# A new interleaving of the attention and state-space stage, with its table work and the last expert block reordered

**Trace summary.** How to read it: one execution, slowest core, us unless ns; L and a number is a source line. 1 busy time by engine, 2 the same in 40 slices (tenths; PEclk the granted TensorE clock), 3 DMA queues, 4 the chain that set the end, 5 groups by cost and what they waited for, 6 DMA issues and landing times.

```text
span 1839.9 us, 22629 instructions
## 1 busy us (share of the span) xinstructions
PE 1747.6 (95%) x8525; PEld 1164.2 (63%) x8525; DVE 1030.9 (56%) x1783; ACT 662.9 (36%) x1171; POOL 100.2 (5%) x101
## 2 busy tenths in 40 slices
PE   7998999999999999999999999989979989999997
PEld 6887877777788877777777555555644434443332
DVE  4988655555579885555576997743553222222223
ACT  5554555444456445555454321221311111111111
POOL 1000000000000000000000500300001000000101
PEclk9999999999999999999999999999989999999999
DMA  7544543435555444443556443323679999999997
GB/s 248 164 149 117 161 117 121 127 115 160 153 172 171 144 152 128 117 128 114 153 157 179 147 143 109 109 92 89 232 309 396 420 419 421 420 419 420 418 420 305
DMA packets 131708, 392.66 MB, mean 213 GB/s; under 512 B 15772, under 2 KB 17584, under 8 KB 107024
## 3 DMA queue, kind: packets, MB, share of 16 engines
q1 hardware_dynamic: 126752, 386.65, 59.8%
q0 software_dynamic: 4848, 4.56, 0.8%
HBM read 387.74 MB, written 11.08 MB: 217 GB/s over the span
## 4 chain that ended last, share of the span: by engine, by line
PE 73%; DVE 16%; DMA 4%; ACT 4%; issue 3%; SPq 0%; POOL 0%; DVEq 0%; ACTq 0%; POOLq 0%
PE bank L1182 13%; PE bank L727 11%; PE bank L729 11%; PE bank L728 11%; PE bank L1199 6%; PE bank L782 5%; DVE r L1292 3%; DVE w_lo L1292 3%; DVE r L1298 3%; PE bank L858 2%; PE bank L695 2%; PE bank L1164 2%; DMA r<-in_w_up 2%; DMA r<-in_w_gate 1%; DVE spare L1292 1%
## 5 line engine op out<-in xcount | busy, mean ns | idle before, releaser
L1292 DVE TENSOR_TENSOR w_lo<-w_raw,w_hi 128x1024 fp32r<-128x1024 f32 x282 | 340.4, 1219 | 235.1 <-ACT w_hi L2306 234.3
L2306 ACT CAST w_hi<-w_raw 128x1024 fp32r<-128x1024 f32 x282 | 294.8, 1050 | 185.4 <-PE bank L729 167.7
L727 PE MATMUL bank<-w_hi,h_hi 128*128 128x512 f32 x800 | 327.0, 409 | 13.5 <-DVE w_lo L1292 13.5
L729 PE MATMUL bank<-w_hi,h_lo 128*128 128x512 f32 x800 | 316.3, 395 | 0.0
L728 PE MATMUL bank<-w_lo,h_hi 128*128 128x512 f32 x800 | 315.2, 394 | 0.0
L727 PEld LDWEIGHTS bank<-w_hi,h_hi 128*128 128x128 f32 x800 | 152.6, 191 | 50.0 <-issue 14.0
L729 PEld LDWEIGHTS bank<-w_hi,h_lo 128*128 128x128 f32 x800 | 152.0, 190 | 33.8
L728 PEld LDWEIGHTS bank<-w_lo,h_hi 128*128 128x128 f32 x800 | 152.8, 191 | 29.4
L782 PE MATMUL bank<-w_raw,h_all 128*128 128x512 f32 (+1 forms) x320 | 142.7, 600 | 1.1 <-DVE h_all L1292 1.1
L2480 ACT ACTIVATE r<-bank,small 128x256 f32<-128x256 f32 (+1 forms) x152 | 64.2, 427 | 209.1 <-DVE small L1295 209.1
L1182 PE MATMUL bank<-r,window 128*64 128x512 f32 (+2 forms) x424 | 114.1, 603 | 5.2 <-DMA r<-in_w_gate 3.4
(11 more groups left out here) (366 smaller groups left out, 2464.6 us busy)
## 6 DMA issues: line engine op xcount, KB each, us to landing
w_raw<-in_w_in SPq DMA_DIRECT2D x236, 512.0 KB, 3.7
r<-in_w_gate SPq DMA_DIRECT2D x25, 1024.0 KB, 20.9
w_raw<-in_w_proj SPq DMA_DIRECT2D x48, 512.0 KB, 3.7
r<-in_w_up SPq DMA_DIRECT2D x21, 1024.0 KB, 24.9
r<-in_w_down SPq DMA_DIRECT2D x20, 1024.0 KB, 21.7
spare<-in_w_down SPq DMA_DIRECT2D x17, 1024.0 KB, 24.5
spare<-in_w_gate SPq DMA_DIRECT2D x15, 1024.0 KB, 19.7
spare<-in_w_up SPq DMA_DIRECT2D x14, 1024.0 KB, 21.7
```

Of the source, the lines that this page charges most:

```text
L727: e.matmul(out_, sh, mh, start=first, stop=False, skip_group_check=shared)
L729: return e.matmul(out_, sl, mh, start=False, stop=last, skip_group_check=shared)
L1292: o.did(v.tensor_tensor(out_, a, b, op), sem, value)
L2306: a.copy(halves(n)[0], raw_of(n)).then_inc(w_hi, 1)
```

**Starting point.**

| | us |
|---|---|
| median of 3 runs | 1841.78 |
| lowest to highest | 1840.66 to 1841.79 |
| the profiled execution | 1841.79 |
| its span in the trace | 1839.9 |
| PE busy | 1747.6 (95%) |
| DVE busy | 1030.9 (56%) |
| ACT busy | 662.9 (36%) |

**Reference program.**

```python
def hybrid_layer(x, mem, positions, ...):
    h = rms_norm_2(x, g_mix)
    proj = h @ w_in
    u_ssm, q, k, v, qi, ki, wi, qm, gates = jnp.split(proj, offs, axis=-1)
    # q, k, qi, ki: norms and rope; qm, km: norms; km, vm = rms_norm_2(mem) @ w_mem_kv
    y_ssm = s5_branch(u_ssm, ...)              # complex scan over the tokens, gelu, gate (w_glu)
    y_dsa = dsa_branch(q, k, v, qi, ki, wi, positions)   # top 64 keys of each token, then softmax, 8 heads of 64
    y_mem = memory_branch(qm, km, vm)          # softmax over the memory, 4 heads of 128
    g_s, g_d, g_m = jnp.split(jax.nn.sigmoid(gates), N_BRANCHES, axis=-1)
    merged = g_s * (y_ssm @ w_up_ssm) + g_d * (y_dsa @ w_up_dsa) + g_m * (y_mem @ w_up_mem)
    x = x + merged @ w_out
    x = x + hier_moe(rms_norm_2(x, g_ffn), ...)          # 32 experts, 2 for each token
    return x
```

**Change tried.** Five things move; the matmuls, activations and vector operations are the same ones, on the same data.

- BRAID has another order, with two entries fewer. Generators lose a `yield` each: `memory` on all four engines, the gate part of `ssm`.
- VectorE's `table` is cut in two; the sums and roundings of the first half now run ahead of `dense(e2["kmv"])` and of `do_split(e2["h"])`, the rest behind them.
- ScalarE runs the whole first table ahead of the split and the projection of u, and the whole second table inside the projection of u (after 2 of its 4 pieces). Before it ran one pass of the first table there and the others inside `ssm`.
- TensorE's scores of the memory attention turn through four PSUM banks (4, 5, 2, 3) in place of two (4, 5), and the gate product takes its banks from the ring of 4, 5, 6 in place of 2, 3.
- In the last expert block the down product of the block before it comes behind the up product, as in the other blocks, in place of between gate and up. `step_of` follows.

```diff
--- before.py
+++ after.py
@@ -88,9 +88,9 @@
 BRIDGE = [6, 3, 2, 1]
 
 
-BRAID = [("S", 3), ("S", 3), ("S", 2), ("S", 0), ("C", 5), ("C", 0), ("S", 1), ("C", 0), ("C", 7), ("S", 1), ("C", 1), ("C", 1), ("C", 1),
-         ("S", 1), ("C", 0), ("C", 1), ("M", 1), ("C", 0), ("C", 1), ("S", 1), ("M", 1), ("C", 1), ("C", 1), ("C", 0), ("M", 1), ("S", 1),
-         ("M", 2), ("S", 0), ("M", 1), ("S", 0), ("M", 1), ("S", 0), ("M", 1), ("M", 0), ("M", 0)]
+BRAID = [("S", 3), ("S", 3), ("S", 2), ("S", 0), ("C", 5), ("C", 0), ("S", 1), ("C", 0), ("C", 7), ("S", 1), ("C", 1), ("C", 1), ("C", 0),
+         ("S", 2), ("C", 0), ("C", 1), ("M", 2), ("C", 0), ("C", 1), ("S", 2), ("C", 0), ("C", 1), ("C", 0), ("M", 1), ("S", 1),
+         ("M", 1), ("S", 0), ("M", 1), ("M", 1), ("M", 1), ("S", 0), ("M", 1), ("M", 0)]
 
 
 UNITS, UNITS_DSA, UNITS_MEM = ([(t, h) for t in range(T) for h in range(0, n, 2)] for n in (HEADS, 8, 4))
@@ -556,9 +556,8 @@
         def step_of(x, kind, j):
 
             if kind == "down":
-                return first_step(x + 1) + (0 if x + 1 == BLOCKS else 2 if x + 1 == BLOCKS - 1 else 4) + j
-            late = 2 if kind == "up" and x == BLOCKS - 1 else 0
-            return first_step(x) + 2 * ("gate", "up").index(kind) + j + late
+                return first_step(x + 1) + (4 if x + 1 < BLOCKS else 0) + j
+            return first_step(x) + 2 * ("gate", "up").index(kind) + j
 
         PLACES = ([spare[4][:, :]] + [R[i][:, :] for i in (6, 8, 9, 10, 7)] + [spare[i][:, :] for i in (1, 2, 3, 5)]
                   + [w_raw[:, i * 2 * D:(i + 1) * 2 * D] for i in range(3)] + [spare[0][:, :], y_flat[:, :], h_flat[:, :], R[3][:, :]])
@@ -1036,7 +1035,6 @@
 
             def memory():
                 yield
-                yield
                 e.wait_ge(heads_ready, 2)
                 transposes(("qTm",), blocks_of(qm3, 4))
                 transposes(("kTm",), blocks_of(kmv[:, :, 0:CH], 4))
@@ -1046,7 +1044,7 @@
                 def products(h, t, dst, alone):
                     return e.matmul(dst, qT_m[:, h, t * P:(t + 1) * P], kT_m[:, h, :], start=True, stop=alone)
                 yield from attention("mem", UNITS_MEM, 4, 128, lambda t: S, products, (), lambda h, b: kmv[:, b, CH + h * 128:CH + (h + 1) * 128],
-                                     [R[9][:, 0:CH], R[9][:, CH:2 * CH]], [R[9][:, 2 * CH:3 * CH], R[9][:, 3 * CH:4 * CH]])
+                                     [R[9][:, 0:CH], R[9][:, CH:2 * CH]], [R[9][:, 2 * CH:3 * CH], R[9][:, 3 * CH:4 * CH]], Banks([4, 5, 2, 3]))
 
             def ssm():
                 await_drained((("u2", 0), 1))
@@ -1086,12 +1084,11 @@
                 e.wait_ge(in_glu, 16)
                 w = R[0][:, :].rearrange("p (k n) -> p k n", k=4)
                 for k in range(0, 4, 2):
-                    b, bank = take(ssm_banks, ("glu", k))
+                    b, bank = take(work, ("glu", k))
                     for j in range(2):
                         for kk in range(4):
                             done = e.matmul(bank[:, j * S:(j + 1) * S], w[:, kk, (k + j) * P:(k + j + 1) * P], ysT[:, kk, :], start=(kk == 0), stop=(kk == 3))
                     done.then_inc(full[b], 1)
-                yield
                 yield
 
             def turn_quarter(q):
@@ -1216,12 +1213,9 @@
                     if x:
                         turn_hidden(x - 1)
                     inner(x, "gate", 1)
-                    if x == BLOCKS - 1:
-                        outer(x - 1, 0)
-                        outer(x - 1, 1)
                     inner(x, "up", 0)
                     inner(x, "up", 1)
-                    if 0 < x < BLOCKS - 1:
+                    if x:
                         outer(x - 1, 0)
                         outer(x - 1, 1)
                     if x == 3:
@@ -1764,6 +1758,11 @@
 
             def table(half):
 
+                table_sums(half)
+                table_turns(half)
+
+            def table_sums(half):
+
                 a16, b1 = (by_k(R[8][:, 0:512], 2 * ST)[:, i * ST + 8 * half:i * ST + 8 * half + 8, :] for i in range(2))
                 turn, whole = (R[i + half][:, :] for i in (2, 0))
                 for i in range(2):
@@ -1774,6 +1773,10 @@
                 for i in range(2):
                     ts(whole[:, i * D:(i + 1) * D], turn[:, i * D:(i + 1) * D], ROUND, None, ADD)
                 o.prev()
+
+            def table_turns(half):
+
+                turn, whole = (R[i + half][:, :] for i in (2, 0))
                 for i in range(2):
                     cols = slice(i * D, (i + 1) * D)
                     stt(turn[:, cols], whole[:, cols], ROUND, turn[:, cols], SUB, SUB, turns_made)
@@ -2262,9 +2263,10 @@
             normalize(x3, normed2)
             feed(n_piece[0] + AHEAD + 4)
             turns()
+            table_sums(0)
             run(dense(e2["kmv"]))
             do_split(e2["h"])
-            table(0)
+            table_turns(0)
             table(1)
             run(dense(e2["u"]))
             causal()
@@ -2577,14 +2576,11 @@
 
             def ssm():
                 copy_blocks(("uT",), uT, 4)
-                run(first_table)
-                yield
-                yield from table(1)
-                yield from idle(5)
+                yield
+                yield from idle(8)
                 g1 = gelu_tmp
                 a.wait_ge(gelu_in, 1)
                 a.activation(g1, g1, ACT.Tanh, scale=0.5 * 2.0 * (2.0 / np.pi) ** 0.5).then_inc(gelu_tanh, 1)
-                yield
                 yield
                 for k in (0, 2):
                     b, bank = await_full(("glu", k))
@@ -2714,10 +2710,9 @@
             rms_factor(x3, normed2)
             feed(n_piece[0] + AHEAD + 4)
             run(dense(e2["kmv"]))
-            first_table = table(0)
-            next(first_table)
+            run(table(0))
             do_split(e2["h"])
-            run(dense(e2["u"]))
+            weave(dense(e2["u"]), table(1), n_pieces(e2["u"]), [2], 2)
             braid(dense(e2["side"]), S=ssm(), C=sparse(), M=memory())
             run(dense(e2["state"]))
             weave(dense(e2["last"]), bridge(), n_pieces(e2["last"]), BRIDGE)
@@ -2923,7 +2917,7 @@
                 load_b(k)
                 load_c(k)
             run(dense(e2["u"]))
-            braid(dense(e2["side"]), S=ssm(), C=idle(14), M=idle(9))
+            braid(dense(e2["side"]), S=ssm(), C=idle(14), M=idle(8))
             run(dense(e2["state"]))
             def bridge():
                 s.wait_ge(states_ready, 4)
```

**Predicted.** The prediction took the attention and state-space stage, bound by TensorE's fixed instruction order, to move the end one for one, ahead of the weight-streaming expert stage. It summed +7 -3.5 -0.5 = +3 us to 1845 us, range 1836 to 1853.

**Outcome.**

| | before, us | after, us |
|---|---|---|
| median of 4 runs | 1841.22 | 1854.35 |
| lowest to highest | 1837.41 to 1841.79 | 1853.40 to 1855.28 |
| the profiled execution | 1841.79 | 1852.42 |
| its span | 1839.9 | 1850.6 |

What follows compares the result with a forecast made beforehand.

Steps and rivals of the forecast that it cites:

- a loss of 7 us at the tables: Attention and state-space stage: TensorE falls about 11 us behind at its start, gets back some, about 7 us stay lost.
- the term that was counted as a gain: Attention part: new interleaving, four score banks and joined memory-branch steps can only remove stalls, taken as 3.5 us won.
- The stage's loss moves the end one for one: Attention and state-space stage: the expert stage cannot start before routing is known, so any change ahead moves the end equally.
- VectorE's sums moved ahead delay the projection of u by 4.2 us: Stage start: sums of 3.8 and 2.9 us precede h_all's scaling, 2.4 us idle covers part; dense work starts 4.2 us later.
- ScalarE's second table ahead of the last copy of u2: Stage start: the copy moves to about 1049 us, TensorE's transposes follow near 1049.3, leaving TensorE about 11 us behind.
- The wait for the rotated queries gives back 3.6 us and some 1 us of clock, and 7 us stay: After the tables: TensorE regains this 3.6 us wait and some 1 us of clock, leaving about 7 us lost.
- The new interleaving, banks and joined steps win 3.5 us: Attention part: they can only remove stalls, about 10 us in all, of which 3.5 us is taken as won.
- The last block's reordering wins 0.5 us: Last expert block: a copy then hides behind matmuls, winning about 0.5 us.
- The prediction's strongest way to the other side: Attention stalls and lost clock, 14 us, nearly all go, early loss hidden: near 1834 us; chance 0.25 for faster overall.

**Why the prediction had the direction right and its size and main source wrong.**

The time went from 1841.22 to 1854.35 us, ratio 1.0077. The prediction said slower, 1845 us with a range up to 1853 us; the measured time lies above the range, and the loss is not where it was forecast. That the direction came out right is in part luck: the forecast rested on a loss of 7 us at the tables, of which about half was there, and most of the loss came from the term that was counted as a gain.

**The main cause.** The new order of the interleaved steps costs 9.4 us of the 14 us that the ratio makes of 1841 us: with the order and its dropped yields alone the kernel took 1850.86 us against 1840.08 us (ratio 1.0051, 1.0032 to 1.0070), and the time from the first scores of the sparse attention to the products of the state-space branch grew from 127.1 to 136.9 us. The largest part in the traces is the end of the list, which alone made this stretch 6.2 us longer and the kernel 0.24% slower (0.10 to 0.38%): it puts the tanh of the gelu ahead of the last exponentials and the copy of y_all in ScalarE's list, and that tanh waits 6.3 us for VectorE, with TensorE's next products behind it. Of the 6.2 us 3.7 us are TensorE's longer waits there and 2.5 us its slower matmuls behind them. In the trace of the kernel after, the same wait:

```profile
1245.72 1.06 ACT L2583 ACTIVATE spare<-spare 128x1024 f32<-128x1024 f32 x1 [6.27 <-DVE spare L1286]
...
1248.04 1.09 ACT L2340 COPY y_all<-bank 128x512 f32<-128x512 f32 x2
1249.18 5.79 PE L781 MATMUL bank<-w_raw,y_all 128*128 128x512 f32 x8 [5.10 <-ACT y_all L2340]
```

Point by point:

- *The stage's loss moves the end one for one.* Right. TensorE reached the state-space products 11.2 us late and the span ended 10.7 us late.
- *VectorE's sums moved ahead delay the projection of u by 4.2 us.* Mis-sized, it was 1.3 us: from TensorE's transposes to the projection it took 4.53 us in place of 3.24 us, with a new wait of 1.27 us. The price of the sums, 6.7 us, was read at a place where GpSimd worked too. Ahead of the split GpSimd was at rest (0.00 us busy from 1010 to 1020 us) and they took 3.7 us, of which VectorE's 2.5 us of idle time covered the larger part. The Trainium skill, page "SBUF — State Buffer", section "SBUF: two separate sides", says that VectorE and GpSimd share one port pair by an exclusive lock, which a VectorE operation with two SBUF inputs contends for with a GpSimd operation that reads SBUF; by that rule such an operation takes longer beside GpSimd, and the trace agrees: two 128x1024 additions took 2.36 us without it and 4.26 us with it in the kernel after.
- *ScalarE's second table ahead of the last copy of u2, a part of the projected state-space input, puts TensorE about 11 us behind.* The mechanism was right, the size was not. TensorE stalled 5.8 us at the copy in place of 0.7 us, and with 2.4 us of slower matmuls behind the stall the interleaving started 7.4 us late, counted from the start of the projection of u. VectorE began the rest of the tables at 1023.0 us and not at 1027.4 us (2.9 us of that is the term above, the rest that this execution was ahead), and took 13.5 us for it and not 15 us, so ScalarE came to the copy at 1042.3 us and not at 1049 us.
- *The wait for the rotated queries gives back 3.6 us and some 1 us of clock, and 7 us stay.* There 5.4 us came back: the wait went, one of 1.0 us came near it, and the two groups of matmuls behind it took 3.9 us in place of 6.6 us. So 2.0 us of the 7.4 us were left at the first scores. With the table edits alone, 8.3 us late at the start became 4.1 us at the first scores, and the whole kernel was 0.22% slower (0.05 to 0.40%), about 4.0 us. With the 1.3 us of the sums the tables cost 3.3 us in the trace of the kernel after and 5.4 us in that with the table edits alone, where 7 were forecast.
- *The new interleaving, banks and joined steps win 3.5 us.* This is the step that failed, by its sign: the stretch lost 9.3 us. The prediction took the stalls of the kernel before as a stock of about 10 us of which a new order can only take away, and never walked through the new list to see who comes behind whom. The stalls went from 11.2 to 17.9 us. The 3.6 us for a probability copy did shrink, to 1.4 us, but joining the norms of the memory branch made a longer block on VectorE, which gave one of 3.8 us (5.4 us with that edit alone, 2.0 us net), a piece of the projection moved behind a state-space step gave one of 3.3 us (0.9 us net with that edit alone), and the end of the list the 5.1 us shown above. The 2.7 us ahead of the gate product stayed to the tenth, as they wait for VectorE's gelu. No gain of the four banks was seen: with the old banks put back in the kernel after, the waits were 15.8 us and the ratio 1.0081 (1.0052 to 1.0109) against 1.0077, an interval too wide to tell a gain of 1 or 2 us.
- *The last block's reordering wins 0.5 us.* Neither shown nor refuted: from the first transposes of hidden rows within that block to the start of the last additions the kernel before took 1834.71 - 1815.38 = 19.33 us and the kernel after 1845.04 - 1826.05 = 18.99 us. But the same stretch took 19.12 to 19.81 us in the five other traces with the old block and 19.49 us in the other trace with the new one, so a gain of 0.3 to 0.5 us is within the scatter. It wasn't run alone.

```profile
1815.38 0.94 PE L1164 MATMUL bank<-consts,r 128*128 128x128 f32 x4
...
1834.71 2.48 DVE L1292 TENSOR_TENSOR x<-x,bank 128x512 f32<-128x512 f32 x4 [1.55 <-PE bank L1241]
```

Those two lines are of the kernel before; the kernel after has:

```profile
1826.05 1.03 PE L1161 MATMUL bank<-consts,r 128*128 128x128 f32 x4
...
1845.04 2.48 DVE L1286 TENSOR_TENSOR x<-x,bank 128x512 f32<-128x512 f32 x4 [1.39 <-PE bank L1235]
```

The prediction's strongest way to the other side, 1834 us, was also added up wrongly: 14 us won from the 1841.8 us of before with the early loss hidden is 1828 us, and 1834 us comes out only if the early loss of 7 us stays.

What stays open: the medians differ by 13.1 us and the profiled spans by 10.7 us. 1.45 us of the gap is that the profiled execution of the kernel after was ahead by that much before the change reached TensorE. That execution of the kernel after took 1852.42 us, less than any of its four timed runs, and where the others lose the rest is not known. No run moved the copy of y_all back ahead of the tanh in the kernel after, so that this alone would win the time back is argued and not shown. In the traces of kernels that have the same instructions up to there, the projection of u started anywhere between 1020.5 and 1029.0 us, so differences of a few us between single executions say nothing; the stretches between two marks within one trace repeated far better (127.13 us both in the kernel before and with the table edits alone).

**What to carry to other kernels.**

An order in which engines walk one list is judged by walking through it: for each instruction that TensorE waits for, look at what stands ahead of it in its own engine's list and what that waits for in turn. A small copy that TensorE needs should not stand behind an activation that waits for a third engine; exponentials and a 1 us copy behind such a tanh cost 6.2 us in the trace here, while a stall of 3.35 us that only moved work cost 0.9 us. A late start of several us can vanish in a wait that lies ahead, so sum delays against the waits on the path and not by themselves, and read the price of a VectorE operation at a place where GpSimd does what it will do there.

**What the runs showed of the hardware.**

The price of a stall on TensorE is more than the stall. The profile's granted clock (the number behind POOL) in two stretches of the kernel after, the first with the 5.77 us stall, the second behind the 5.10 us stall:

```profile
1040.00:1050.00 10.00, 6.42 (x19) 4.83 (x20) 0.75 (x3) 4.02 (x5) 3.87 (x3) 0.66 0.04 14
...
1250.00:1260.00 10.00, 10.00 (x31) 5.29 (x30) 1.55 (x3) 1.50 (x5) 0.00 (x0) 0.83 0.00 1
```

Behind the first, 8 matmuls of 128x256 took 3.49 us in place of 1.99 us; behind the second, 8 of 128x512 took 5.79 us in place of 3.70 us, that is partly at 1.2 GHz in place of 2.4 GHz. Whether the clock falls is not the same every time: behind a stall of 2.71 to 2.72 us the 32 matmuls of the gate product took 8.86 us in six of the eight traces and 7.17 us in two, those of the kernel after and of the kernel before with the new order alone.
